# Fifteen unread identity matmuls ahead of the transposes of the first norm's output, and the sub-key wait at its first reader

## The edit

```diff
@@ -884,6 +884,8 @@
             pe.wait_ge(m_late, 1)
             for f in range(2):
                 late(PS[:, 4 + f, :], mT_late, C_OUT + 4 + 2 * f, False, True)
+            for x in range(15):
+                nc.tensor.matmul(PS[:, 0, 0:P], identity[:, :], identity[:, :], start=True, stop=True)
             for f in range(2):
                 turn_half(h1, f, (6, 7), h1_done, h_tr)
 
@@ -899,14 +901,15 @@
 
             def score_query(g):
                 pe.wait_ge(qy_tev, g + 1)
-                if g >= 2:
+                if g == 0:
+                    pe.wait_ge(sub_in, 16)
+                elif g >= 2:
                     pe.wait_ge(qy_sev, g - 1)
                 for j in range(4):
                     ins = nc.tensor.matmul(PS[:, 4 + g % 2, j * P:j * P + P], qyT[:, g % 2, j, :],
                                            sub[:, 4 * g + j, :], start=True, stop=True)
                 ins.then_inc(qy_s, 1)
 
-            pe.wait_ge(sub_in, 16)
             for g in range(4):
                 if g >= 2:
                     pe.wait_ge(qy_ev, g - 1)
```

## The program it belongs to

```python
y = (g_attn * attn_d + g_conv * conv_d) @ w_out[l] + b_out[l]
h = layer_norm(DEEPNORM_ALPHA * h + y, ln1_g[l], ln1_b[l])      # "the first norm" below
f = peer_ffn(h, peer_wq[l], peer_subkeys[l], peer_u[l], peer_v[l])
h = layer_norm(DEEPNORM_ALPHA * h + f, ln2_g[l], ln2_b[l])

# in peer_ffn, for the tokens tb of a block
q = (tb @ wq).reshape(PEER_TOKEN_BLOCK, PEER_HEADS, 2, PEER_DKEY // 2)
s = jnp.einsum('thpc,hpnc->thpn', q, subkeys)                   # scores against the sub-keys
sv, si = lax.top_k(s, K)                                        # the search, and what follows it
act = gelu(einsum('td,thkd->thk', tb, u_tab[e]))                # computed here for all 16384 experts
out = einsum('thk,thkd->td', coef, v_tab[e])
```

## Where the time went without the edit

| | us |
|---|---|
| median of the runs | 860.76 |
| the profiled execution's own time | 860.86 |
| its span on the slowest core (core 6) | 859.1 |
| spans of all 8 cores | 851.6 to 859.1 |

### Profiler output for the unedited kernel

One profiled execution on the slowest core, in us unless ns is written; L12 is line 12 of the kernel. 1 busy time (PEld: TensorE's weight loads), 2 busy tenths in 40 slices (PEclk: granted clock), 3 DMA queues, 4 the chain that ended last, 5 costly groups with the idle time before them and its releaser, 6 DMA issues.

```text
span 859.1 us, 11265 instructions; the slowest of 8 cores (851.6 to 859.1 us)
## 1 busy us (share of the span) xinstructions
PE 817.1 (95%) x4043; PEld 664.4 (77%) x4043; DVE 704.0 (82%) x1087; ACT 569.8 (66%) x925; POOL 37.4 (4%) x75
## 2 busy tenths in 40 slices
PE   7799999999999989997999999999999999999996
PEld 4587998897879967864874588888888777787774
DVE  5963247885879598886789999999998999999987
ACT  4773324554977378654742599988987777777774
POOL 1030010000000121000000000000000000000000
PEclk9999999999999999998999999999999999999999
DMA  9440314445011288699689999999999999999994
GB/s 241 169 124 5 105 26 140 144 134 177 1 46 59 75 265 265 194 322 348 214 259 314 299 326 311 304 307 306 306 309 332 330 339 327 331 336 331 336 329 164
DMA packets 55739, 198.66 MB, mean 231 GB/s; under 512 B 7188, under 2 KB 7348, under 8 KB 55556
## 3 DMA queue, kind: packets, MB, share of 16 engines
q1 hardware_dynamic: 51552, 187.19, 66.5%
q0 software_dynamic: 3984, 10.68, 5.0%
q10 hardware_dynamic: 148, 0.07, 0.1%
HBM read 196.33 MB, written 0.52 MB: 229 GB/s over the span
## 4 chain that ended last, share of the span: by engine, by line
PE 46%; DVE 21%; DMA 16%; issue 10%; ACT 6%; POOL 1%; SPq 0%; ACTq 0%; DVEq 0%; POOLq 0%
PE ps L729 11%; DMA raw<-in_v 11%; PE ps L542 9%; DVE part L1375 9%; PE ps L544 8%; PE ps L543 8%; ACT part L1007 4%; DMA raw<-in_weights 3%; PE ps L625 2%; ACT hot L1314 1%; DMA cd<-in_b_conv_proj 1%; DMA sub<-in_subkeys 1%; DVE hot L1857 1%; PE ps L925 1%; PE ps L788 1%
## 5 line engine op out<-in xcount | busy, mean ns | idle before, releaser
L1375 DVE TENSOR_TENSOR part<-raw,part 128x1024 fp32r<-128x1024 f32 x319 | 380.5, 1220 | 59.1 <-ACT part L1007 57.3
L1007 ACT ACTIVATE part<-raw 128x1024 fp32r<-128x1024 f32 x319 | 327.5, 1054 | 84.6 <-DMA raw<-in_v 32.4
L542 PE MATMUL ps<-part,c_hi 128*128 128x512 f32 x256 | 103.1, 403 | 7.8 <-DVE c_lo L1875 7.1
L544 PE MATMUL ps<-part,c_lo 128*128 128x512 f32 x256 | 100.0, 391 | 0.0
L543 PE MATMUL ps<-part,c_hi 128*128 128x512 f32 x256 | 99.9, 390 | 0.0
L542 PE MATMUL ps<-part,h1T_hi 128*128 128x512 f32 x238 | 97.9, 411 | 1.2 <-DMA sub<-in_subkeys 1.2
L543 PE MATMUL ps<-part,h1T_hi 128*128 128x512 f32 x238 | 94.0, 395 | 0.0
L544 PE MATMUL ps<-part,h1T_lo 128*128 128x512 f32 x238 | 93.9, 394 | 0.0
L729 PEld LDWEIGHTS ps<-hT,part 128*128 128x128 f32 x576 | 91.9, 189 | 0.3
L729 PE MATMUL ps<-hT,part 128*128 128x346 f32 (+1 forms) x576 | 92.1, 321 | 0.0
L542 PE MATMUL ps<-part,hT 128*128 128x512 f32 x192 | 80.2, 418 | 4.8 <-DVE part L1375 4.0
(11 more groups left out here) (298 smaller groups left out, 1193.0 us busy)
## 6 DMA issues: line engine op xcount, KB each, us to landing
raw<-in_u SPq DMA_DIRECT2D x128, 512.0 KB, 5.5
raw<-in_v SPq DMA_DIRECT2D x128, 512.0 KB, 11.0
raw<-in_weights SPq DMA_DIRECT2D x96, 512.0 KB, 7.2
xin<-in_x POOLq DMA_DIRECT2D x6, 512.0 KB, 3.5
k_swap<-kT POOLq DMA_DIRECT2D x32, 32.5 KB, 2.1
xin<-in_x SPq DMA_DIRECT2D x2, 512.0 KB, 6.4
tg<-in_gate_bias POOLq DMA_DIRECT2D x4, 256.0 KB, 6.0
sub<-in_subkeys POOLq DMA_DIRECT2D x1, 1024.0 KB, 10.5
```

The source lines that it names most:

```text
L542: nc.tensor.matmul(dst, w_hi, x_hi, start=first, stop=False)
L544: return nc.tensor.matmul(dst, w_lo, x_hi, start=False, stop=last)
L1007: nc.scalar.activation(hi(i), raw(i), ACT.Copy).then_inc(hi_made, 1)
L1375: nc.vector.tensor_tensor(lo(i), raw(i), hi(i).bitcast(F32), ALU.subtract).then_inc(lo_made, 1)
```

## On the chip

Change in run time: -0.45%.

The changed kernel runs in 0.9955 of the time of the kernel before, interval 0.9939 to 0.9971. A second comparison gave 0.9956, interval 0.9939 to 0.9973. Against the profiled 860.86 us that is 3.9 us less (2.5 to 5.3), which is inside 2% and clear of no change. The profiled execution took 856.55 us, its slowest core 854.8 us. In some executions, of every kernel here, some cores run for a long stretch (162 us in the profiles kept) at a granted clock of 0.81 and take longer; times, and cores of a profile, that were disturbed in this way are left out unless the text says otherwise.

A forecast was written before the change was run, and what follows sets the result against it. The prediction took TensorE's work ahead of the search at 437 us to set the dates of the later search, compute and transfer stages. 860.86 less 4.5 us (1.74 + 2.8) gave 856.3 us; 8-in-10 range 855.0 to 859.6.

The forecast's parts named there:

- the first 48 matmuls: Query matmuls after the transposes of h: without slow steps they take 11.2 us instead of 13.97, a gain of 2.8 us.
- the sum: Gain forecast for the slowest core: 1.74 us from an earlier query start plus 2.8 us from faster query matmuls, 4.5 us.
- The fill fits the hole: Ahead of h's transposes: 30 identity passes at 0.107 us take 3.2 us in a 3.78 us hole and cost nothing.
- the two rows, 0.101 and 0.128: Per-pass times in us of L905 and L788, the nearest existing matmul rows, used to bound the fill at 3.0 to 3.8 us.
- The clock is held: TensorE stays at 2.4 GHz through the transposes and query matmuls on the slowest core: chance 0.60, at 856.3 us.
- The rival with 0.22: The clock still falls among the eight short transposes behind the fill, costing 1.65 us: 858.0 us, chance 0.22.
- The queries start 2.06 us behind the transposes: Fast transposes and the moved wait start the queries at 403.48 us instead of 405.22, 1.74 us sooner.
- The wait costs nothing at its new place: At score_query, about 420 us, the sub-keys have long landed (405.17), so the moved wait delays nothing.
- the rival has 1.28: The fill does not hold the clock, or only the moved wait counts: 1.28 us gained, 859.6 us, chance 0.08.
- A microsecond won ahead of the search arrives at the end: Later stages follow TensorE, so a microsecond it gains before 437 us shortens the whole time by one.
- The rival that the transfers of the v stage absorb it: The v stage, at 327 GB/s, is bound to a date set by other cores' traffic: 860.8 us, chance 0.04.
- Slower by a late fill: The fill runs at the lower clock, 6.4 us, making transposes 2.6 us late: 862.2 us, chance 0.06.

## Afterwards

### Why the prediction was right, and where its sizes were off

It was right in the direction, in its main mechanism (the filled hole keeps the clock, and TensorE's gain reaches the end) and in the size within its range: 856.3 us forecast, 0.9955 x 860.86 = 857.0 us measured, 856.55 us in the profiled execution. Two of its steps missed: the size of the first 48 matmuls, and the sum's taking the fill and the wait for two independent terms. That the profiled execution came within 0.25 us of the forecast is partly luck. It was to be core 6 that ends last, with a span of 854.6 us; it was core 2, with 854.8. Core 2 started the output projection's last part at 390.03 us, 0.8 us ahead of core 6 before (390.81), a difference that lies ahead of the change; from there to the end it took 3.5 us less (464.7 against 468.3), not the 4.5 that the prediction wanted on every late core.

- **The fill fits the hole.** Forecast 0.107 us a pass, measured 0.1115. Reckoned as the forecast was, 30 passes from 396.90 end at 400.25, 0.40 us ahead of the transposes and not 0.57; the wait of 0.24 us in the trace counts from the end of the last one's way through the array. The bounds from the two rows, 0.101 and 0.128, hold the pass. It cost nothing: from A to the first transposes it is 10.62 us before and after.
- **The clock is held.** On all 16 cores of two profiles. The rival with 0.22, that it would fall among the transposes, did not come about with both edits in place. Something near it did with the wait at its old place: six of eight cores fell, behind the transposes and not among them, with 1.4 to 2.8 us more for 48 matmuls than the cores that kept the clock. The Trainium skill ("TensorE: Matmul & The Clock Gate", Part 1: The HAM clock gate) says that activity releases the throttle and that the count of matmuls at the lower clock varies from run to run; the trace agrees: before the change 6 to 14 of the query matmuls were slow, on eight cores with one program.
- **The queries start 2.06 us behind the transposes.** Measured 2.06 to 2.07 on all 16 cores. Core 5 of the kernel before could serve as the measure, since its first transposes had run at the upper clock.
- **The first 48 matmuls.** This is the term that was mis-sized. Forecast 13.97 - 11.2 = 2.8 us. After, they take 11.4, because the third chunk costs 0.18 us (forecast at most 0.1) and the first step 0.02 more. More weighs that 13.97 us was core 6's, one of the longer slow rows of its execution; the mean core had 13.3 (12.5 to 14.0). On the mean core the term is 1.9 us, and with 1.7 us from the start the sum is 3.7, not 4.5. Core 6 itself gained 4.3, as forecast but for 0.2.
- **The wait costs nothing at its new place.** The sub-keys took 10.5 us in the changed kernel too (core 2), and no wait of TensorE on them is left. Alone, the moved wait brought 1.6 us at the search where the rival has 1.28. But the working priced the wait and the fill as two independent terms, and they are not: 0.8 and 1.6 us apart, 3.7 together. Had the wait stayed, the same sum would have forecast 2.8 us for the fill, and 0.8 would have come. The step that is missing is the wait as a hole: up to 1.9 us of idle time behind the transposes, which lost the clock again.
- **A microsecond won ahead of the search arrives at the end.** From A to the first matmul of the v stage it was 258.0 us on the mean core before and 254.4 in both profiles of the changed kernel: 3.6 us of 3.7. To the last one it was 459.3 before and 456.2 and 455.4 after, 3.1 and 3.9 us less. The rival that the transfers of the v stage absorb it falls: from its first to its last matmul that stage took 201.3 us before, 201.7 and 201.1 after, and single cores lie between 200.5 and 202.3 in all three.
- **Slower by a late fill.** Doubling the fill showed the mechanism without the double price a pass: 2.6 us at the search for 2.9 us of delay.

### What to carry to other kernels

When TensorE waits for a serial stretch on other engines and then starts dense work, look at the steps of the first matmuls behind it: a row at the double step is a cost that the wait's own duration does not show. Unread matmuls in the hole are free as long as they end before the data is there, so fill the hole nearly to its end: with half of it filled two of 16 cores still lost the clock here. Every hole up to the dense work counts, so price a wait in this stretch together with the fill and not apart. Where TensorE is paced by another engine behind the hole, the same remedy only moves the waiting.

### What the runs showed of the hardware that was not expected

- Whether the clock falls differs from core to core on one program: with 0.24 us of waiting ahead of the transposes none of 32 cores lost it, with 1.81 us two of 16, with 2.25 us six of eight, with 2.70 us eight of eight, the holes behind being the same. What decides it on a core is open; with the wait at its old place it was not the length of the wait (lost with 0.96 us, kept with 1.83).
- The slow rows made the cores differ: 46.4 to 48.4 us from A to the search before, 43.9 to 44.1 after, in two profiles. Part of what looks like scatter between cores of one program was the clock.
- A pass of the identity matmul that rewrites the same 128 columns takes 0.1115 us (60 in 6.69 us), between L905's 0.101 and L788's 0.128.
